# First feed-forward norm factor behind the up projection, and four unsplit pairs instead of one

## The edit

Chunks of x times the gain alone are split into `h_hi` and `h_lo` (and copied to `xn`) as soon as they are updated, so the up projection reads operands without `rinv`. VectorE multiplies each pair by `rinv` afterwards (`scale_pair`): a split pair in place in `us` behind its sum, an unsplit pair straight from PSUM, where ScalarE copied it before. The column sum of squares moves into the first two units, behind seven of the eight blocks of each. Three up units are split while x is updated, two ahead of the reciprocal and one behind it. The unsplit pairs are 3, 8, 14 and 20 instead of 0. The multiplication, not the sum, now releases a pair's banks.

```diff
@@ -89,7 +89,7 @@
 GT = T // P
 NG = UP // GT
 WHOLE_KC = KC // GT
-WHOLE_PAIRS = (0,)
+WHOLE_PAIRS = (3, 8, 14, 20)
 WHOLE = ([U_UP0 + 2 * i + k for i in WHOLE_PAIRS for k in range(2)] + [U_UP1 + GT * i + GT - 1 for i in range(2, NG)]
          + list(range(U_DN1, U_END)))
 
@@ -140,6 +140,10 @@
 
 def raw_slot(u):
     return u % RAW0 if u < U_X else (RAW0 + u - U_X) % RAW
+
+
+def wholes_to(i):
+    return sum(k <= i for k in WHOLE_PAIRS)
 
 
 def splits_to(u):
@@ -504,8 +509,8 @@
 
 
         OUT0_SPLITS = {0: (U_S, U_S + 1), 2: (U_S + 2,), 4: (U_S + 3,)}
-        BEFORE_NORM1 = range(U_UP0, U_UP0 + 2)
-        AFTER_NORM1 = range(U_UP0 + 2, U_UP0 + AHEAD)
+        UP0_EARLY = {3: U_UP0 + 0, 4: U_UP0 + 1, 6: U_UP0 + 2}
+        UP0_LATER = range(U_UP0 + len(UP0_EARLY), U_UP0 + AHEAD)
 
         SPLIT = [u for u in range(U_END) if u not in WHOLE]
 
@@ -779,35 +785,31 @@
                 hi(u)
             for c in range(KC):
                 act.wait_ge(x_updated, c + 1)
+                gained_hi(1, c)
                 square_block(1, c, x[:, c, NORM_X[1]])
-            for u in BEFORE_NORM1:
+                s.activation(xn[:, c, :], x[:, c, NORM_X[1]], ACT.Copy, scale=gain_at(1, c)).then_inc(xn_ready, 1)
+                if c in UP0_EARLY:
+                    hi(UP0_EARLY[c])
+            for u in UP0_LATER[0:2]:
                 hi(u)
             roots(1)
-            for c in range(KC):
-                act.wait_ge(xn_ready, c + 1)
-                s.activation(h_hi[:, c, :], xn[:, c, :], ACT.Copy).then_inc(hi_ready, 1)
             s.activation(warm[:, :], eps_col[:, :], ACT.Gelu_apprx_tanh)
-            for u in AFTER_NORM1:
+            for u in UP0_LATER[2:3]:
                 hi(u)
 
             def up_low(i):
 
-                act.wait_ge(unit_done, U_UP0 + 2 * i + 2)
+                if i not in WHOLE_PAIRS:
+                    act.wait_ge(unit_done, U_UP0 + 2 * i + 2)
                 if i in WHOLE_PAIRS:
-
-                    if i:
-                        act.wait_ge(u_summed, i)
-                    if i >= 2:
-                        act.wait_ge(conv2, 2 * (i - 1))
-                    s.activation(us[i % 2][:, :, :], ps[:, pair_banks(i), 0:WIN0], ACT.Copy).then_inc(u_summed, 1)
                     return
                 if i >= 2:
-                    act.wait_ge(u_summed, i - 1)
+                    act.wait_ge(u_scaled, i - 1)
                 s.activation(u_lo[i % 2][:, :, :], ps[:, pair_banks(i), WIN0:2 * WIN0], ACT.Copy).then_inc(u_half, 1)
 
             def mid(i):
 
-                act.wait_ge(u_summed, i + 1)
+                act.wait_ge(u_scaled, i + 1)
                 if i >= 2:
                     act.wait_ge(ylo_ready, i - 1)
                 for k in range(2):
@@ -822,10 +824,13 @@
                 act.wait_ge(y_mul, i + 1)
                 s.activation(y_hi[:, i, :], cv[i % 2][:, 1, :], ACT.Copy).then_inc(yhi_ready, 1)
 
+            up_low(0)
+            for u in UP0_LATER[3:]:
+                hi(u)
             for i in range(FC):
                 hi(U_UP0 + 2 * i + AHEAD)
-                up_low(i)
                 if i:
+                    up_low(i)
                     gelu(i - 1)
                 hi(U_UP0 + 2 * i + AHEAD + 1)
                 mid(i)
@@ -1113,35 +1118,39 @@
                 x_add(c, c % 4, U_OUT0 + c + 1, slice(0, WIN0))
                 if c >= 2:
                     add_square(1, c - 1)
+                if c:
+                    h_lo_part(1, c - 1)
+                if c - 1 in UP0_EARLY:
+                    lo(UP0_EARLY[c - 1])
+            h_lo_part(1, KC - 1)
             add_square(1, KC - 1)
-            for u in BEFORE_NORM1:
+            for u in UP0_LATER[0:2]:
                 lo(u)
             inverses(1)
-            dve.wait_ge(rinv_ready, 2)
-
-            def norm1_lo(c):
-                dve.wait_ge(hi_ready, KC + c + 1)
-                v.tensor_tensor(h_lo[:, c, :], xn[:, c, :], h_hi[:, c, :].bitcast(F32), ALU.subtract).then_inc(lo_ready, 1)
-
-            for c in range(KC):
-                v.scalar_tensor_tensor(xn[:, c, :], x[:, c, :], gain_at(1, c), rinv[:, 0:WIN0], ALU.mult,
-                                       ALU.mult).then_inc(xn_ready, 1)
-                if c:
-                    norm1_lo(c - 1)
-            norm1_lo(KC - 1)
-            for u in AFTER_NORM1:
+            for u in UP0_LATER[2:3]:
                 lo(u)
 
             def up_sum(i):
 
                 if i in WHOLE_PAIRS:
                     return
-                dve.wait_ge(u_half, sum(k not in WHOLE_PAIRS for k in range(i + 1)))
+                dve.wait_ge(u_half, i + 1 - wholes_to(i))
                 if i:
-                    dve.wait_ge(u_summed, i)
+                    dve.wait_ge(u_summed, i - wholes_to(i))
                 if i >= 2:
                     dve.wait_ge(conv2, 2 * (i - 1))
                 v.tensor_tensor(us[i % 2][:, :, :], ps[:, pair_banks(i), 0:WIN0], u_lo[i % 2][:, :, :], ALU.add).then_inc(u_summed, 1)
+
+            def scale_pair(i):
+                summed = ps[:, pair_banks(i), 0:WIN0] if i in WHOLE_PAIRS else us[i % 2][:, :, :]
+                if i in WHOLE_PAIRS:
+                    dve.wait_ge(unit_done, U_UP0 + 2 * i + 2)
+                    if i >= 2:
+                        dve.wait_ge(conv2, 2 * (i - 1))
+                else:
+                    dve.wait_ge(u_summed, i + 1 - wholes_to(i))
+                v.tensor_tensor(us[i % 2][:, :, :], summed, rinv[:, 0:WIN0].unsqueeze(1).broadcast_to([P, 2, WIN0]),
+                                ALU.mult).then_inc(u_scaled, 1)
 
             def conv(i):
 
@@ -1166,9 +1175,15 @@
                 v.tensor_tensor(y_lo[:, i, :], cv[i % 2][:, 1, :], y_hi[:, i, :].bitcast(F32),
                                 ALU.subtract).then_inc(ylo_ready, 1)
 
+            up_sum(0)
+            for u in UP0_LATER[3:]:
+                lo(u)
+            scale_pair(0)
             for i in range(FC):
                 lo(U_UP0 + 2 * i + AHEAD)
-                up_sum(i)
+                if i:
+                    up_sum(i)
+                    scale_pair(i)
                 lo(U_UP0 + 2 * i + AHEAD + 1)
                 if i:
                     product(i - 1)
@@ -1520,26 +1535,34 @@
                 out0(c, order).then_inc(unit_done, 1)
 
 
-            for m in range(UP):
-                u = U_UP0 + m
-                if m == 0:
-                    sum_squares(1)
-                if m >= 4:
-                    pe.wait_ge(u_summed, m // 2 - 1)
-                if u in WHOLE:
-                    pe.wait_ge(w_loaded[raw_slot(u)], 16 * loads_to(u))
-                    for c in range(KC):
-                        pe.wait_ge(xn_ready, c + 1)
-                        ins = mm(ps[:, m % 4, 0:WIN0], w_raw[raw_slot(u)][:, c * P:(c + 1) * P], xn[:, c, :], start=c == 0,
-                                 stop=c == KC - 1)
+            def up0_blocks(m, blocks):
+                if blocks[0] == 0:
+                    if m >= 4:
+                        pe.wait_ge(u_scaled, m // 2 - 1)
+                    u = U_UP0 + m
+                    if u in WHOLE:
+                        pe.wait_ge(w_loaded[raw_slot(u)], 16 * loads_to(u))
+                        pe.wait_ge(xn_ready, KC)
+                        for c in blocks:
+                            ins = mm(ps[:, m % 4, 0:WIN0], w_raw[raw_slot(u)][:, c * P:(c + 1) * P], xn[:, c, :],
+                                     start=c == 0, stop=c == KC - 1)
+                        ins.then_inc(unit_done, 1)
+                        return
+                    pe.wait_ge(w_lo_ready, splits_to(U_UP0 + m))
+                for c in blocks:
+                    if m < 2:
+                        pe.wait_ge(lo_ready, KC + c + 1)
+                    ins = both(m % 4, w_parts(U_UP0 + m, c), h_parts[:, c, :, :], c == 0, c == KC - 1)
+                if blocks[-1] == KC - 1:
                     ins.then_inc(unit_done, 1)
-                    continue
-                pe.wait_ge(w_lo_ready, splits_to(u))
-                for c in range(KC):
-                    if m < 4:
-                        pe.wait_ge(lo_ready, KC + c + 1)
-                    ins = both(m % 4, w_parts(u, c), h_parts[:, c, :, :], c == 0, c == KC - 1)
-                ins.then_inc(unit_done, 1)
+
+            for m in range(2):
+                up0_blocks(m, range(7))
+            sum_squares(1)
+            for m in range(2):
+                up0_blocks(m, range(7, KC))
+            for m in range(2, UP):
+                up0_blocks(m, range(KC))
             for c in range(KC):
                 if c >= 2:
                     pe.wait_ge(x_updated, KC + c - 1)
```

More of the change, by code:

```diff
@@ L355, in trunk @@
         consts = sem("consts")
+        u_scaled = sem("u_scaled")
         xn_ready = sem("xn_ready")
```

## The computation

```python
def rms_norm(x, g):
    y = xf * lax.rsqrt(jnp.mean(xf * xf, axis=-1, keepdims=True) + EPS)
    return (y * g.astype(jnp.float32)).astype(x.dtype)

def conv_ffn(h, w_up, conv_w, conv_b, w_down):
    u = h @ w_up
    up = jnp.pad(u, ((0, 0), (CONV_WIDTH - 1, 0), (0, 0)))
    c = conv_b + sum(up[:, i:i + T] * conv_w[i] for i in range(CONV_WIDTH))
    g, val = jnp.split(c, 2, axis=-1)
    return (jax.nn.gelu(g) * val) @ w_down
...
        h = rms_norm(x, norm_ffn[layer])
        x = x + conv_ffn(h, ffn_w_up[layer], ffn_conv_w[layer], ffn_conv_b[layer],
                         ffn_w_down[layer])
```

## The kernel as it stood

| | |
|---|---|
| time, median of 3 runs (lowest to highest) | 492.17 us (491.93 to 493.51) |
| the profiled execution: its time / its span | 491.95 us / 490.0 us |
| spans of the 8 cores | 486.7 to 490.0 us |
| TensorE (PE) busy, share of the span | 462.4 us, 94% |
| VectorE (DVE) busy | 347.6 us, 71% |
| ScalarE (ACT) busy | 322.8 us, 66% |
| TensorE's share of the chain that ended last | 76% |
| read from memory | 100.96 MB, 207 GB/s over the span |

### Profiler output for the unedited kernel

How to read it: one execution, slowest core, us unless ns; L and a number is a source line. 1 busy time by engine, 2 the same in 40 slices (tenths; PEclk the granted TensorE clock), 3 DMA queues, 4 the chain that set the end, 5 groups by cost and what they waited for, 6 DMA issues and landing times.

```text
span 490.0 us, 7670 instructions; the slowest of 8 cores (486.7 to 490.0 us)
## 1 busy us (share of the span) xinstructions
PE 462.4 (94%) x2847; PEld 378.5 (77%) x2847; DVE 347.6 (71%) x619; ACT 322.8 (66%) x538; POOL 19.1 (4%) x40
## 2 busy tenths in 40 slices
PE   7999899999999887999999999999996999999994
PEld 6977688788788886899999999999685555555431
DVE  4775662326927867999999998878896579887312
ACT  6748934233489716888888886655776599886322
POOL 5001110000203000000000000000000000000000
PEclk8899999999999998999999999999999799999998
DMA  8994122232211698998755565999995484999940
GB/s 231 335 310 152 37 93 87 95 118 82 94 44 44 194 327 316 310 336 249 214 147 174 151 177 163 256 343 344 326 327 187 144 249 157 313 319 333 341 161 21
DMA packets 30871, 101.73 MB, mean 208 GB/s; under 512 B 3489, under 2 KB 4658, under 8 KB 30834
## 3 DMA queue, kind: packets, MB, share of 16 engines
q1 hardware_dynamic: 30466, 100.37, 64.8%
q10 hardware_dynamic: 368, 0.87, 0.7%
HBM read 100.96 MB, written 0.26 MB: 207 GB/s over the span
## 4 chain that ended last, share of the span: by engine, by line
PE 76%; DVE 11%; ACT 6%; issue 3%; POOL 1%; DMA 1%; POOLq 0%; ACTq 0%; SPq 0%; DVEq 0%
PE ps L1327 22%; PE ps L1320 10%; PE ps L1321 10%; PE ps L1322 10%; PE ps L1329 10%; DVE w_lo L973 4%; PE ps L1711 4%; PE ps L1564 3%; ACT w_hi L664 2%; POOL sbG L641 1%; DVE rinv L995 1%; DMA w_raw<-w_mix 1%; PE ps L1405 1%; PE ps L1471 1%; PE ps L1681 1%
## 5 line engine op out<-in xcount | busy, mean ns | idle before, releaser
L973 DVE TENSOR_TENSOR w_lo<-w_raw,w_hi 128x1024 fp32r<-128x1024 f32 (+2 forms) x160 | 179.8, 1152 | 56.0 <-ACT w_hi L664 55.7
L664 ACT ACTIVATE w_hi<-w_raw 128x1024 fp32r<-128x1024 f32 (+2 forms) x160 | 155.2, 997 | 46.3 <-PE ps L1322 39.6
L1327 PE MATMUL ps<-h_parts,w_hi 128*128 128x388 f32 x336 | 98.7, 364 | 2.0 <-DVE us L1144 1.1
L1329 PE MATMUL ps<-h_parts,w_lo 128*128 128x194 f32 x336 | 85.3, 254 | 0.0
L1327 PEld LDWEIGHTS ps<-h_parts,w_hi 128*128 128x128 f32 x336 | 63.4, 189 | 2.7 <-DVE us L1144 1.4
L1329 PEld LDWEIGHTS ps<-h_parts,w_lo 128*128 128x128 f32 x336 | 64.3, 191 | 0.0
L1327 PE MATMUL ps<-y,w_hi 128*128 128x384 f32 x176 | 50.5, 361 | 0.0
L1329 PE MATMUL ps<-y,w_lo 128*128 128x192 f32 x176 | 44.0, 250 | 0.0
L1320 PE MATMUL ps<-w_hi,h_parts 128*66 128x512 f32 (+1 forms) x102 | 41.8, 410 | 0.0
L1320 PE MATMUL ps<-h_hi,w_hi 128*128 128x194 f32 (+1 forms) x112 | 38.2, 341 | 2.5 <-DVE w_lo L1022 2.5
L1321 PE MATMUL ps<-w_lo,h_parts 128*66 128x512 f32 (+1 forms) x102 | 38.4, 377 | 0.0
(11 more groups left out here) (250 smaller groups left out, 780.9 us busy)
## 6 DMA issues: line engine op xcount, KB each, us to landing
w_raw<-w_up SPq DMA_DIRECT2D x88, 512.0 KB, 8.2
w_raw<-w_mix SPq DMA_DIRECT2D x51, 512.0 KB, 9.0
w_raw<-w_down SPq DMA_DIRECT2D x22, 512.0 KB, 9.0
w_raw<-w_down SPq DMA_DIRECT2D x16, 384.0 KB, 3.6
w_raw<-w_down SPq DMA_DIRECT2D x16, 320.0 KB, 3.0
xv<-xT SPq DMA_DIRECT2D x3, 512.0 KB, 8.0
w_raw<-w_mix SPq DMA_DIRECT2D x4, 256.0 KB, 6.3
x<-xT SPq DMA_DIRECT2D x2, 388.0 KB, 12.2
```

The source lines that it names most:

```text
L664: s.activation(w_hi[split_slot(u)][:, 0:cols], w_raw[raw_slot(u)][:, 0:cols], ACT.Copy).then_inc(w_hi_ready, 1)
L973: v.tensor_tensor(w_lo[split_slot(u)][:, 0:cols], w_raw[raw_slot(u)][:, 0:cols], w_hi[split_slot(u)][:, 0:cols].bitcast(F32), ALU.subtract ...
L1327: mm(ps[:, bank, 0:2 * n], w[0], hi_lo.rearrange("p a t -> p (a t)"), start=first, stop=False, skip_group_check=True)
L1329: return mm(ps[:, bank, 0:n], w[1], hi_lo[:, 0, :], start=False, stop=last, skip_group_check=True)
```

## A guess before measuring

TensorE was taken to bound most of the stretch, VectorE level beside it. 0.6 + 36 x 2.34 + 8 x 2.85 = 107.6 us against 112.7 gained 5 us, less about 1 of new waits: 488.2 us, range 486.0 to 490.9.

## Timing with the edit

New time over old: 0.9918, so faster.

The changed kernel takes 488.37 us (median; 488.11 to 488.99) against 492.61 us for the kernel before on the same chips: the ratio is 0.9918, 95% interval 0.9899 to 0.9936, or 4.0 us less (3.2 to 5.0); the two medians themselves differ by 4.2 us. Three of the six executions of the changed kernel, in which cores ran at a visibly lower granted clock and which took 508 to 546 us, are left out; none of the six before was such.

A forecast was written before the change was run, and what follows sets the result against it.

The forecast's parts named there:

- The gap at the norm: TensorE's 12.8 us between output projection and first split unit would shrink to the column sum, about 0.6 us.
- An unsplit unit: In the up projection on TensorE, an unpaced unsplit unit was estimated at 2.85 us, with eight of them.
- The forecast rival: Up projection: unsplit units keep 3.64 us each, stretch 114 us, kernel 493.7 us; chance of slower 0.07.
- some 4 us more in the loop: VectorE gets 22 multiplications of about 0.5 us and loses three pairs of weight differences of 1.14 us each.
- start some 9 us earlier: VectorE's work in the up projection would start some 9 us earlier, with four unsplit pairs letting it catch up.
- About 1 us of new waits: TensorE would newly wait about 1 us in the up projection, mostly before pairs 3 to 5.
- The next stages should keep the shift: Stages from the down projection on should keep the time gained before them: 5 us, with about 1 us of new waits.
- 36 x 2.34: Up projection on TensorE: 36 split units of about 2.34 us each, within the 107.6 us forecast.
- the sum for the stretch: Last output-projection to first down-projection matmul: 0.6 + 36 x 2.34 + 8 x 2.85 = 107.6 us, against 112.7.

## Afterwards

### Why the prediction was right, and which of its steps missed

**The main cause.** The change made the kernel 4.0 us faster (ratio 0.9918, 0.9899 to 0.9936) because TensorE no longer waits for the first feed-forward norm, and because four unsplit pairs take enough work off VectorE to hide the multiplication that replaced that wait. Neither part gained by itself in the form tried. "The stretch" here is the time from the start of the last output-projection matmul with high weights to that of the first one of the down projection; on the cores of one kernel it is equal within 0.2 us:

| norm factor | which pairs are unsplit | stretch | time against before |
|---|---|---|---|
| ahead of the product (before) | pair 0 | 113.1 us | 1 |
| ahead | pairs 3, 8, 14, 20 | 116.0 us | 1.0063, slower |
| behind the product | pair 3 | 113.1 us | 1.0034, slower |
| behind (the change) | pairs 3, 8, 14, 20 | 107.8 us | 0.9918, faster |

The second row differs from the first in more than the number: with pair 0 split, TensorE's first unit waits 4.96 us for split operands instead of 2.46 for `xn`. The norm factor ahead with pair 0 and three more pairs unsplit was not run.

**The gap at the norm was forecast to fall from 12.8 us to the column sum: right in mechanism.** The first up matmul now follows the last of the output projection by 0.09 us. The column sum, estimated at 0.6 us, waits for nothing and takes 0.21 from its start to that of the next matmul; its own row lasts 0.51, but the rows overlap.

**An unsplit unit was estimated at 2.85 us: it takes 2.58 to 2.62.** The four unsplit pairs take 5.24, 5.15, 5.16 and 5.16 us, 20.7 in all, where eight units were put at 22.8: 2.1 us too high. The old pair's row of 7.27 us, from whose last part the estimate came, was at first paced by VectorE's chunks, which end 0.60 us apart, and ran in part at a lower clock (0.57 granted from 186.5 to 189 us and 0.68 from 189 to 191), and such a row lasts to the modelled end of its last matmul: pair 3's lasts 5.54 us, and the next matmul starts 5.24 us after its start. The forecast rival, that each unit keeps 3.64 us, did not happen. Against a split pair (4.69 us) leaving out the split costs TensorE 10 to 12%. The Trainium skill, on the page FP8 and Floating Point Precision, section TensorE Precision Notes, says that a true float32 product takes four passes. The trace agrees: if a pass takes one cycle of the 2.4 GHz level (granted clock 1.00) for each column, four passes of 194 columns are 0.323 us, an estimate by that page, and a pair's time over its 16 blocks is 0.322 to 0.328.

**VectorE was forecast to need some 4 us more in the loop, to start some 9 us earlier, and to catch up at the unsplit pairs: right.** Counted from the spacing of rows it is 4.3 us: 18 multiplications of 0.59 and four of 0.48, less six weight differences of 1.14 and three sums of 0.48. The forecast left the three sums out and put a multiplication at 0.5, and the two nearly cancel. The first sum of pair 1 starts 15.0 us behind the last output-projection matmul with high weights instead of 23.6. A split pair then recurs every 5.19 us on VectorE, against 4.69 us of TensorE (two units of 2.34), so it falls behind by half a microsecond with each; an unsplit pair saves two weight differences (1.14 us each) and a sum. With the factor behind the product but only one unsplit pair TensorE ran at VectorE's pace, 5.20 us a pair, and the whole gain was gone. With four, and the multiplication cut to 2 of 194 tokens for the split pairs, the stretch lost only 1.0 us more, of 7.2 us taken off VectorE.

**About 1 us of new waits was forecast, mostly ahead of pairs 3 to 5:** there is one of 0.9 us, ahead of pair 3, whose banks wait for the multiplication of pair 1. The starts of the pairs show a little more: the 18 split pairs took 86.7 us, 2.5 above 36 x 2.34, where column sum and waits were put at 1.6.

**"The next stages should keep the shift" is the step that missed.** The stretch gained 5.4 us, more than forecast (5 less 1 of waits), but the kernel 4.0. In the profiled executions about 1.0 us goes in two places behind the stretch. The down projection spans 50.4 us from its first to its last start instead of 50.2, since VectorE, behind by then, hands over the last `y` late. TensorE's weight loads for it, before and after, with the idle time ahead of them:

```profile
L1327 PEld LDWEIGHTS ps<-y,w_hi 128*128 128x128 f32 x176 | 33.0, 188 | 0.0
L1342 PEld LDWEIGHTS ps<-y,w_hi 128*128 128x128 f32 x176 | 33.0, 188 | 0.3 <-DVE y L1175 0.3
```

With the multiplication of the split pairs cut to 2 of 194 tokens it spans 50.2 again. The time from its end to the last feed-forward's first down matmul, with the attention in it, went from 118.2 to 119.0 us in the mean of the cores (116.5 to 119.1, now 118.3 to 119.7). There TensorE's longest wait for the attention's probabilities `pr` grew, before and after:

```profile
PE ps L1593 <- DVE pr L1217: 1.6, 1, 1.6
PE ps L1616 <- DVE pr L1232: 1.9, 1, 1.9
```

It is 1.6 to 1.7 us on all cores of the three kernels whose stretch is 113 us or more, and 1.9 to 2.0 on all cores of the two with a shorter one. A part of the rest goes with the granted clock of the attention (below): before, one core kept 1.00 over its first 50 us, four had 0.97 and three 0.93; now four have 0.97 and four 0.93. What lengthens the wait, and whether the change or chance moved the clock, stays open: each kernel has one profile, and nothing that would tell them apart was tried.

So two errors cancelled: the sum for the stretch came out some 1.3 us too long, mostly by the unsplit units, and the shift was not kept whole. That the predicted 488.2 us lies so near the measured time is in part luck.

### What to carry to other kernels

A per-token factor commutes with a product, so a norm's root and reciprocal can run beside the first matmuls instead of ahead of them; but the multiplication then falls on the engine that evicts, and the gain stands only if that engine's period for one tile (here 5.19 us) is brought under TensorE's (4.69) on average. Where TensorE and the splitting engine are level, a few unsplit tiles are the cheap currency: each pair cost TensorE about 0.5 us and gave VectorE about 2.8. Which pairs, and how many, was not varied beyond one and four. Two changes of which each alone loses (1.0034 and, with pair 0 split, 1.0063) can win together (0.9918), so price the pair, not the parts. And a gain inside one stage is not yet a gain of the kernel: here 5.4 us became 4.0.

### What the runs showed of the hardware that was not expected

TensorE's granted clock fell at the norm, and it cost nothing there. From 182 to 195 us the kernel before had a mean of 0.87 of full speed on four cores and 0.74 on the other four, after waits of 1.6 and 2.5 us; yet the stretch is the same on all eight (113.0 to 113.2 us). The lower clock does lengthen the unsplit pair, 7.27 to 7.50 us at 0.87 and 7.63 to 8.43 at 0.74, but the first split unit behind it waits for its low weights anyway, and that wait shrinks by as much: from 0.89 us on core 0 to 0.53 on core 3 and to none on the slowest. Core 3 of the kernel before, to be held against core 0's rows of 7.27 us and 0.89:

```profile
185.14 7.63 PE L1533 MATMUL ps<-xn,w_raw 128*128 128x194 f32 x32 [2.46 <-DVE xn L1127]
193.30 0.44 PE L1327 MATMUL ps<-h_parts,w_hi 128*128 128x388 f32 x1 [0.53 <-DVE w_lo L973]
```

In the changed kernel, which feeds TensorE throughout, the clock over the same 13 us was 1.00 on all eight cores. With the norm factor ahead and pairs 3, 8, 14 and 20 unsplit it fell to 0.74 and was back by 195 us:

```profile
182.00:195.00 13.00, 6.49 (x27) 5.65 (x28) 10.02 (x23) 7.73 (x15) 0.00 (x0) 0.74 1.02 337
195.00:205.00 10.00, 9.67 (x66) 9.19 (x65) 9.79 (x13) 8.81 (x13) 0.00 (x0) 1.00 0.91 284
```

In the attention, where TensorE idles several times, cores of one execution differ: before, core 4 kept 1.00 and core 0 had 0.91 over the same 40 us, and the time from the end of the down projection to the last feed-forward's first down matmul was 116.5 and 118.7 us. Over all 40 cores of the five profiled kernels that time goes with the granted clock of the 50 us behind the down projection: 116.3 to 116.5 us at 1.00 (three cores), 117.7 to 118.5 at 0.97 and 118.7 to 119.8 at 0.93. The two rows are core 4's and core 0's of the kernel before:

```profile
345.00:385.00 40.00, 34.97 (x250) 26.62 (x249) 30.43 (x50) 27.61 (x54) 0.00 (x0) 1.00 0.77 252
```

```profile
345.00:385.00 40.00, 34.99 (x240) 26.54 (x239) 29.48 (x49) 26.09 (x52) 0.00 (x0) 0.91 0.77 254
```

The slowest core sets the time, so such differences of 2 us are as large as half of this gain.

VectorE's multiplication costs 0.56 us by itself, but its spacing depends on its neighbour: 0.58 us behind the sum that it reads, 0.48 us ahead of an independent subtraction (in the changed kernel a sum starts at 220.69 us, its multiplication at 221.27 and the next weight difference at 221.75). The Trainium skill, on the page VectorE: DVE Perf Modes, section "The TRN2 errata — SBUF-src ops pay a fixed extra latency per instruction", gives (N + 151) / 0.96 ns for a float32 `tensor_tensor` add. For N = 388 that is 561 ns, an estimate by that page for the multiplication, and the trace agrees: 561 to 566 ns, for the multiplication that reads the sum from `us`.
